# A fused decoder-layer kernel: modulation chunks in pairs, selection products one chunk behind, rows through GpSimd, unread products in TensorE's waits

**Profiler page.** One profiled execution on the slowest core, in us unless ns is written; L12 is line 12 of the kernel. 1 busy time (PEld: TensorE's weight loads), 2 busy tenths in 40 slices (PEclk: granted clock), 3 DMA queues, 4 the chain that ended last, 5 costly groups with the idle time before them and its releaser, 6 DMA issues.

```text
span 1196.8 us, 22083 instructions
## 1 busy us (share of the span) xinstructions
PE 1145.1 (96%) x8994; PEld 1009.9 (84%) x8994; DVE 678.7 (57%) x1511; ACT 402.5 (34%) x793; POOL 92.5 (8%) x138
## 2 busy tenths in 40 slices
PE   5699999998899999999999999999999999999998
PEld 4588887446487799999999877669999999999998
DVE  0635671753889877777886734364445454444440
ACT  3322233451367665565555523431010110100000
POOL 2000002001301710000000012100000000000000
PEclk8899999997999999999999999989999999999999
DMA  9596663011302021112224257532332333243340
GB/s 317 153 275 185 197 187 95 1 36 39 103 2 80 2 80 49 40 73 80 81 80 133 88 197 261 200 119 75 100 91 88 88 88 98 77 121 97 92 123 27
DMA packets 141502, 129.15 MB, mean 108 GB/s; under 512 B 17230, under 2 KB 135451, under 8 KB 139340
## 3 DMA queue, kind: packets, MB, share of 16 engines
q1 hardware_dynamic: 137356, 86.89, 24.7%
q0 software_dynamic: 4064, 41.11, 9.4%
HBM read 124.58 MB, written 3.41 MB: 107 GB/s over the span
## 4 chain that ended last, share of the span: by engine, by line
PE 83%; DVE 7%; DMA 3%; ACT 3%; issue 2%; SPq 1%; POOL 0%; ACTq 0%; DVEq 0%
PE psV L1216 21%; PE psV L963 14%; PE psA L1216 11%; PE psA L700 7%; PE psV L1084 3%; PE psV L900 2%; PE psV L924 2%; PE psA L943 2%; PE psV L656 2%; PE psV L762 2%; PE psA L1013 2%; PE psA L911 1%; DMA r<-cache_idx,rows_of 1%; PE psV L665 1%; DMA tok<-w_ada 1%
## 5 line engine op out<-in xcount | busy, mean ns | idle before, releaser
L963 PE MATMUL psV<-r_r,wide_r 128*128 128x260 f32 x1536 | 207.5, 288 | 3.5 <-DVE msk L2058 2.9
L963 PEld LDWEIGHTS psV<-r_r,wide_r 128*128 128x128 f32 x1536 | 190.4, 189 | 6.3 <-issue 3.6
L1493 ACT ACTIVATE wring<-psV 128x512 f32<-128x512 f32 x128 | 76.2, 597 | 91.8 <-PE psV L963 69.3
L1216 PE MATMUL psV<-qiz_r,wring_r 128*128 128x260 f32 x528 | 93.9, 283 | 0.0
L2059 DVE TENSOR_REDUCE msk<-wring 128x8 f32<-128x512 f32 x128 | 86.5, 676 | 0.0
L700 PE MATMUL psA<-wide_r,wring_r 128*128 128x260 f32 x432 | 79.8, 289 | 6.5 <-DVE hT_r L2298 6.4
L2257 DVE TENSOR_TENSOR wide<-wide,psV 128x520 f32<-128x520 f32 x22 | 15.3, 695 | 124.0 <-PE psV L1216 124.0
L1216 PEld LDWEIGHTS psV<-qiz_r,wring_r 128*128 128x128 f32 x528 | 76.2, 188 | 0.0
L1216 PE MATMUL psA<-qiz_r,wring_r 128*128 128x260 f32 x352 | 70.9, 283 | 0.0
L1216 PE MATMUL psA<-qiz_r,r_r 128*128 128x260 f32 x352 | 70.9, 283 | 0.0
L1216 PE MATMUL psA<-hT_r,r_r 128*128 128x260 f32 x352 | 70.8, 283 | 0.0
(11 more groups left out here) (526 smaller groups left out, 2581.6 us busy)
## 6 DMA issues: line engine op xcount, KB each, us to landing
wring<-w_ffn_in SPq DMA_DIRECT2D x44, 512.0 KB, 3.8
wide<-w_ada SPq DMA_DIRECT2D x11, 1024.0 KB, 6.6
wring<-w_ffn_out SPq DMA_DIRECT2D x16, 704.0 KB, 4.6
tok<-w_ada SPq DMA_DIRECT2D x9, 1024.0 KB, 7.7
wring<-w_in SPq DMA_DIRECT2D x24, 256.0 KB, 3.5
wring<-w_out SPq DMA_DIRECT2D x8, 512.0 KB, 6.7
wide<-w_out SPq DMA_DIRECT2D x2, 2048.0 KB, 8.6
wring<-w_in SPq DMA_DIRECT2D x20, 128.0 KB, 2.6
```

Source lines behind the costliest of these rows:

```text
L963: mm = pe.matmul(kx[m % 2][:, hf, :], w, wtab[:, b % 2, l, 2 * k + hf, :], start=(k == 0 and w is high and l == 0), stop=(k == 1 and w is ...
L1216: mm = pe.matmul(out[:, hf, 0:HT], w[:, k, :], x[:, hf * HT:(hf + 1) * HT], start=(k0 + k == 0 and x is xh and w is high), stop=(k0 + k == ...
L1493: A(sq2[m % 2].rearrange("p (x n) -> p x n", x=2), kx[m % 2][:, :, 0:256], ACT.Square).then_inc(kx_squared, 1)
```

**Timings so far.**

| | us |
|---|---|
| median of three runs | 1199.0 (1198.61 to 1200.11) |
| the profiled execution, its own time | 1198.61 |
| its span, first to last instruction | 1196.8 |
| what lies around the span | 1.8 |
| TensorE busy | 1145.1 |
| VectorE busy | 678.7 |
| ScalarE busy | 402.5 |
| GpSimd busy | 92.5 |

**Computes.**

```
mod = silu(c) @ w_ada + b_ada                 # w_ada 1024 x 6144: 9 rows of c
shift_m, scale_m, gate_m, shift_f, scale_f, gate_f = split(mod, 6)
h = x * rsqrt(mean(x * x) + eps) * g_norm_mix * (1 + scale_m) + shift_m
... = split(h @ w_in)                         # w_in 1024 x 2024
```

**Change tried.** Loads: chunks 0 to 7 come in pairs (`ada_col`): an even chunk brings 256 columns of scale_m, the next one the same columns of shift_m, so that two chunks finish two pieces of the hidden state. The eight chunks have slots that no early tile of w_in and no high part of the hidden state needs. SP's queue is mats, x, chunk 0, the selection matrix, chunks 1 to 3, then a wait (for the roots of the rows, `x_squared`, and the turned x), the first tile of w_in, chunks 4 to 7, three tiles, chunk 8, the constants, and then one tile and one chunk (n + 5) in turn. The rows of samples and condition, the gains and the bias are issued by GpSimd, 17 DMAs. GpSimd's two fills come later.

Norm: ScalarE squares and sums the rows of x before they are turned, with the sum in the same instruction (`row_squares`), takes one small root, VectorE one small reciprocal; five products by ones spread the result over the partitions (`spread_roots`), and VectorE multiplies it in (`norm_x`). VectorE, not ScalarE, takes the turned x out of PSUM.

Modulation: for each pair VectorE makes the gain and scales the samples (`pair_scale`), ScalarE scales the two prompt pieces (`scale_pair`), VectorE shifts the samples (`pair_shift`), ScalarE makes the high parts with the shift as bias (`high_pair`), VectorE the low parts (`pair_low`). The first three weight tiles get a high part each in a buffer of its own.

TensorE: `ada_turn(c - 1)` stands behind `ada_chunk(c)`, as before, but its result is now wanted at once; between the chunks 1 to 5 there are two products that nobody reads (`keep_busy`), further ones at the start; pieces 0 and 1 of the first tile stand behind chunk 6, and pieces 6 and 7 of the first two tiles after pieces 0 to 5 of the second.

The diff, cut to its core:

```diff
-ada_at = [wring[:, 0:2048], wring[:, 2048:4096], wflat[:, 0:2048], wflat[:, 2048:4096], r1[:, 5200:7248],
+ada_at = [r1[:, 1024:3072], r1[:, 3072:5120], wflat[:, 8320:10368], wflat[:, 10368:12416], r1[:, 5200:7248],
...
+ada_col = lambda c: (c // 2 + (0 if c % 2 else 4)) if c < 8 else c
...
-        sp.dma_start(aslot(c), wada[:, :, c * 256:(c + 1) * 256]).then_inc(ada_w[c if c < 8 else 6 + c % 2], 16)
-
-    ada_load(0)
-    ada_load(1)
...
-    sp.dma_start(gin[N_GAIN:N_GAIN + 48, :], row("b_ada")).then_inc(gain_loaded, 16)
-    ada_load(2)
-    sp.dma_start(sel[:], a["k_sel"]).then_inc(sel_loaded, 16)
-    for c in range(3, 8):
-        ada_load(c)
-    sp.dma_start(rope[:], a["k_rope"]).then_inc(const_loaded, 16)
...
+        sp.dma_start(aslot(c), wada[:, :, ada_col(c) * 256:(ada_col(c) + 1) * 256]).then_inc(ada_w[c if c < 8 else 6 + c % 2], 16)
...
+    ada_load(0)
+    sp.dma_start(sel[:], a["k_sel"]).then_inc(sel_loaded, 16)
+    for c in range(1, 4):
+        ada_load(c)
+    sp.wait_ge(x_squared, 6)
+    sp.wait_ge(a_full, 3)
+    sp.wait_ge(small_turned, 2)
+    win_load(0)
+    for c in range(4, 8):
+        ada_load(c)
+    for n in range(1, 4):
+        win_load(n)
+    ada_load(8)
+    constants()
+    for n in range(4, len(win_tiles)):
+        win_load(n)
         if n == 5:
             sp.dma_start(wuq, a["w_uq"][0].rearrange("(k p) h d -> p k (h d)", p=128)).then_inc(wres_loaded, 16)
             sp.dma_start(wukv[:], a["w_ukv"][0].rearrange("(k p) h d -> p k (h d)", p=128)).then_inc(wres_loaded, 16)
-        if n >= 4:
-            ada_load(n + 4)
-    for c in range(22, 24):
-        ada_load(c)
+        ada_load(n + 5)
+    ada_load(23)
...
+    def turn_gains():
+        pe.wait_ge(gain_loaded, 16 * 14)
+        pe.transpose(psV[:, 1, 1, 0:N_GAIN + 48], gin, ident[0:N_GAIN + 48, 0:N_GAIN + 48]).then_inc(small_turned, 1)
+
+    def spread_roots():
+        pe.wait_ge(eps_set, 4)
+        for t in range(4):
+            pe.matmul(rps[:, t * 128:(t + 1) * 128], ones, diag[:, t, :], start=True, stop=True, skip_group_check=True)
+        pe.matmul(rps_s, ones[0:NB, :], diags, start=True, stop=True, skip_group_check=True).then_inc(small_turned, 1)
...
+    def project(wn, n, ks):
...
+            pe.wait_ge(in_split, wn)
+        high, low = pieces(winhigh_of(wn - 1)), pieces(winlow[(wn - 1) % 4])
+        for kk in ks:
+            if wn <= 2 and kk % 2 == 0:
+                pe.wait_ge(h_split, 3 * (kk // 2 + 1))
+            for w, x in ((high, hT_hi), (high, hT_lo), (low, hT_hi)):
+                for hf in range(2):
+                    mm = pe.matmul(sa(n)[:, hf, 0:HT], w[:, kk, :], x[:, kk, hf * HT:(hf + 1) * HT],
+                                   start=(kk == 0 and w is high and x is hT_hi), stop=(kk == KD - 1 and w is low),
+                                   skip_group_check=True)
+        return mm
+
+    def keep_busy(n, out, w, x):
+        for _ in range(n):
+            pe.matmul(out, w, x, start=True, stop=True, skip_group_check=True)
+
+    pe.wait_ge(eps_set, 2)
+    keep_busy(5, sa(0)[:, 0, 0:256], r1[:, 8000:8128], r1[:, 8000:8256])
+    pe.wait_ge(in_loaded, 16)
+    two = mats[:, 0:2, :].rearrange("p a n -> p (a n)")
+    turn_x(0)
+    keep_busy(1, sv(0)[:, 0, 0:256], ones, two)
+    turn_x(1)
+    turn_cond()
+    turn_x(2)
+    turn_samples()
+    turn_x(3)
+    pe.wait_ge(a_free, 2)
+    keep_busy(2, sa(1)[:, 0, 0:256], ones, two)
+    pe.wait_ge(small_taken, 2)
...
-    for c in range(8):
+    tile0, tile1 = A_proj[0][0], A_proj[0][1]
+    ada_chunk(0)
+    spread_roots()
+    turn_gains()
+    pe.wait_ge(small_taken, 3)
+    pe.wait_ge(a_free, 3)
+    for c in range(1, 8):
         ada_chunk(c)
-        if c >= 1:
-            ada_turn(c - 1)
-        if 1 <= c <= 4:
-            for k in range(2 * c - 2, 2 * c):
-                pe.wait_ge(sq_written, k + 1)
-                for hf in range(2):
-                    mm = pe.matmul(sa(A_SS)[:, hf, 0:HT], ones, sqx[:, k, hf * HT:(hf + 1) * HT],
-                                   start=(k == 0), stop=(k == KD - 1), skip_group_check=True)
-            if c == 4:
-                mm.then_inc(a_full, 1)
+        ada_turn(c - 1)
+        if c == 6:
+            project(1, tile0, (0, 1))
+        elif c < 6:
+            keep_busy(2, sa(tile1)[:, 1, 0:256], ones, xT[:, 0, 0:256])
     ada_turn(7)
+    project(1, tile0, (2, 3, 4, 5))
+    project(2, tile1, (0, 1, 2, 3, 4, 5))
...
-    for k in range(KD):
-        A(sqx[:, k, :], xT[:, k, :], ACT.Square).then_inc(sq_written, 1)
-    act.wait_ge(eps_set, 1)
-    act.wait_ge(a_full, A_SS + 1)
-    A(halves(sd[:, 0, :]), sa(A_SS)[:, :, 0:HT], ACT.Sqrt, scale=1.0 / D, bias=epsc[:]).then_inc(a_free, 1)
...
+    def row_squares(j):
+        act.wait_ge(in_w[j], 16)
+        act.wait_ge(x_squared, 1 + j)
+        A(rowdump, xtok[:, j, :], ACT.Square, accum_out=rowsq[:, j:j + 1]).then_inc(x_squared, 1)
...
+    A(rowdump[0:NB], xsam, ACT.Square, accum_out=rowsq[0:NB, 4:5]).then_inc(x_squared, 1)
+    A(stat[0:1, 0, 0:1], epsc[0:1], ACT.Sqrt)
+    row_squares(0)
+    row_squares(1)
+    act.wait_ge(small_turned, 1)
+    A(cT[:, :, 0:9], psV[:, 1, 1, 0:72].rearrange("p (k n) -> p k n", k=KD), ACT.Identity).then_inc(small_taken, 1)
+    row_squares(2)
+    row_squares(3)
+    act.wait_ge(x_squared, 5)
+    A(rowsq, rowsq, ACT.Sqrt, scale=1.0 / D, bias=epsc[:]).then_inc(x_squared, 1)
+    act.wait_ge(small_turned, 3)
+    A(xT[:, :, SEQ:T], psV[:, 1, 0, 0:64].rearrange("p (k n) -> p k n", k=KD), ACT.Identity).then_inc(small_taken, 1)
+    act.wait_ge(small_turned, 5)
+    A(gT[:], psV[:, 1, 1, 0:N_GAIN + 48], ACT.Identity).then_inc(small_taken, 1)
+
...
+    def scale_pair(i):
+        act.wait_ge(x_normed, 2 * i + 2)
+        act.wait_ge(scale_in, i + 1)
+        for k in (2 * i, 2 * i + 1):
+            A(hT[:, k, 0:SEQ], hT[:, k, 0:SEQ], ACT.Identity, scale=amod[:, 0, k, 0:1]).then_inc(hT_scaled, 1)
+
+    def high_pair(i):
+        act.wait_ge(hT_scaled, 2 * i + 2)
+        act.wait_ge(shift_in, i + 1)
+        A(hT_hi[:, 2 * i:2 * i + 2, SEQ:T], hT[:, 2 * i:2 * i + 2, SEQ:T], ACT.Identity).then_inc(h_high, 1)
+        for k in (2 * i, 2 * i + 1):
+            A(hT_hi[:, k, 0:SEQ], hT[:, k, 0:SEQ], ACT.Identity, bias=modT[:, k, 0:1]).then_inc(h_high, 1)
+
+    scale_pair(0)
+    high_pair(0)
+    scale_pair(1)
     win_high(0)
+    high_pair(1)
+    scale_pair(2)
+    high_pair(2)
+    scale_pair(3)
     win_high(1)
-    act.wait_ge(hT_done, 1)
-    A(hT_hi[:, :, SEQ:T], hT[:, :, SEQ:T], ACT.Identity).then_inc(h_high, 1)
-    for k in range(KD):
-        act.wait_ge(hT_scaled, k + 1)
-        A(hT_hi[:, k, 0:SEQ], hT[:, k, 0:SEQ], ACT.Identity, bias=modT[:, k, 0:1]).then_inc(h_high, 1)
-    act.wait_ge(zeroed, 2)
+    high_pair(3)
+    win_high(2)
...
+    for j in range(4):
+        if j == 2:
+            v.wait_ge(small_turned, 2)
+        else:
+            v.wait_ge(a_full, A_XT[j] + 1)
+        src = (sv(0) if j == 2 else sa(A_XT[j])).rearrange("p b n -> p (b n)").rearrange("p (k n) -> p k n", k=KD)
+        v.tensor_copy(xT[:, :, j * 128:(j + 1) * 128], src).then_inc(eps_set if j == 2 else a_free, 1)
+    v.wait_ge(x_squared, 6)
+    link(v.reciprocal(rowsq, rowsq))
+    v.wait_ge(in_loaded, 16)
+    for t in range(4):
+        v.tensor_scalar(diag[:, t, :], ident, rowsq[:, t:t + 1], None, ALU.mult)
+    v.tensor_scalar(diags, ident[0:NB, 0:NB], rowsq[0:NB, 4:5], None, ALU.mult).then_inc(eps_set, 1)
...
+    def norm_x(k):
+        v.tensor_tensor(hT[:, k, 0:SEQ], xT[:, k, 0:SEQ], rps, ALU.mult).then_inc(x_normed, 1)
+
+    def pair_scale(i):
+        p = slice(2 * i, 2 * i + 2)
+        v.wait_ge(ada_done, 2 * i + 1)
+        link(v.scalar_tensor_tensor(amod[:, 0, p, :], modT[:, 8 + 2 * i:10 + 2 * i, :], 1.0,
+                                    gT[:, p].unsqueeze(2).broadcast_to([128, 2, 9]), ALU.add, ALU.mult))
+        v.tensor_tensor(hs[:, p], hs[:, p], amod[:, 0, p, 1:9], ALU.mult).then_inc(scale_in, 1)
+
+    def pair_shift(i):
+        p = slice(2 * i, 2 * i + 2)
+        v.wait_ge(ada_done, 2 * i + 2)
+        v.wait_ge(scale_in, i + 1)
+        v.tensor_tensor(hs[:, p], hs[:, p], modT[:, p, 1:9], ALU.add).then_inc(shift_in, 1)
+
+    def pair_low(i):
+        p = slice(2 * i, 2 * i + 2)
+        v.wait_ge(shift_in, i + 1)
+        v.wait_ge(h_high, 3 * i + 1)
+        v.tensor_tensor(hT_lo[:, p, SEQ:T], hs[:, p], hT_hi[:, p, SEQ:T].bitcast(F32), ALU.subtract).then_inc(h_split, 1)
+        for x in range(2):
+            k = 2 * i + x
+            v.wait_ge(h_high, 3 * i + 2 + x)
+            v.scalar_tensor_tensor(hT_lo[:, k, 0:SEQ], hT[:, k, 0:SEQ], modT[:, k, 0:1], hT_hi[:, k, 0:SEQ].bitcast(F32),
+                                   ALU.add, ALU.subtract).then_inc(h_split, 1)
...
+    link(v.tensor_tensor(hs, xT[:, :, SEQ:T], rps_s.unsqueeze(1).broadcast_to([128, KD, NB]), ALU.mult))
+    norm_x(0)
+    norm_x(1)
+    v.wait_ge(small_taken, 3)
...
-    for c in range(8):
```

(76 more changed lines are left out.)

179 lines of the change are left out of this document (76 added, 103 removed).

**Outcome.** The kernel now needs 1.2% less time.

The changed kernel took 1182.43 us (median of 4 runs, 1180.29 to 1189.92), the kernel before 1198.85 beside it: a ratio of 0.988 with a 95% interval of 0.9849 to 0.9912, faster by 16.4 us. The profiled execution took 1180.58, its span is 1178.8 where before's was 1196.8: 18.0 us against the 17.8 forecast. Over the fifteen executions of these three series the median is 1185.0; four lie within the forecast's own 1178 to 1184, and two above 1189 (1189.92 and 1190.34). So two things want an explanation: why the sum held, and what moves the other executions.

What follows compares the result with a forecast made beforehand. TensorE, busy 96% of the span, was taken as the bound, with gain only in the start: 16.1 us up to chunk 8 plus 1.7 at chunk 9, 1198.6 - 17.8 = 1180.8 us; own range 1178 to 1184, wider range 1176 to 1189.

Steps and rivals of the forecast that it cites:

- Chunk 7's load: On SP's queue: landing forecast at 37.9 us, the middle between 37.25 and 38.55; before, it landed at 37.05.
- Both dips: SP's queue at 260 GB/s from 8 to 10 us and 282 from 14 to 18, around short rows; worth 1.3 us.
- The start: Chain from rows through squares, roots and gains to chunk 5, ending at 33.8 us; counted as hidden behind loads.
- the allowance of 5 us: Time allowed for GpSimd's row transfers to land, against 1.6 to 3.6 us for stores; called generous.
- the slack of 1.1 us: Before chunk 6: TensorE through chunk 5 at 33.8 us, chunk 6's load landing at 34.9.
- Just hidden: The start's chain counted as covered by the loads, nothing in the sum; without cover, up to 3 us.
- From chunk 7 to chunk 8: Instruction-by-instruction stretch from 37.9 us to tile 3's end at 57.2, where chunk 8 follows; gain 16.1 us.
- rival 4: VectorE and ScalarE fall behind, pairs pile up behind chunk 7: one late 1183.8, all four 1192.8; chance 0.05 beyond forecast's range.
- Chunk 9: Behind chunk 8: loaded ahead of two large weights, so its wait of 1.69 us goes; counted as 1.7.
- rival 2: Projections become bound by loads, gain given back at chunk 10 or behind; at most 6.4 us, 1187.2; chance 0.11.
- Rival 1: Cold TensorE, low clock after short waits behind chunk 7; about 4 us, 1184.8; chance 0.14.
- Rival 3: GpSimd's queue late: each us the gains come after 21.4 us is lost; up to 1206.4; chance 0.06.

Runs made afterwards that it cites:

- run 3: Changed kernel with the rows of condition, samples, gains and bias back on SP's queue: 1183.24 us, ratio 0.9889 to the kernel before.
- run 1: The changed kernel again, no edit: median 1185.0 us, ratio 0.9898 to the kernel before.
- run 9: The changed kernel once more, no edit, on another chip: median 1187.83 us, ratio 0.9887 to the kernel before.
- run 2: Changed kernel with all 18 unread products left out: 1187.58 us, ratio 0.9905 to the kernel before.
- run 10: Changed kernel with seven unread products ahead of chunk 0 instead of two, and none between the chunks: 1183.05 us, ratio 0.9877 to the kernel before.
- run 4: Changed kernel with chunks 0 to 7 unpaired, in column order again: 1189.82 us, ratio 0.9924 to the kernel before.
- run 5: Kernel before, with chunks 8 to 23 loaded one place earlier on SP's queue: 1197.03 us, ratio 1.0013 to the kernel before.
- run 6: Changed kernel with GpSimd issuing the 14 gain rows only behind the squares: 1193.14 us in one execution, kernel before 1196.24.
- run 7: Changed kernel with seven unread products ahead of chunk 0 instead of two: 1180.83 us, ratio 0.9873 to the kernel before.
- run 8: Changed kernel with the gains' turn ahead of chunk 0, samples' copy earlier, three unread products behind chunk 0: 1180.55 us, ratio 0.9875 to the kernel before.
- run 11: run 7 with projection pieces moved into the waits for loads, and some high and low parts made earlier: 1180.32 us, ratio 0.984 to the kernel before.
- run 12: run 8 and run 11 together, with three unread products behind chunk 0 instead of seven ahead: 1179.34 us, ratio 0.9838 to the kernel before.

**Why the prediction held, point by point.**

- **Chunk 7's load.** 37.63 against 37.9 (37.25 to 38.55). Both dips went with the rows; run 3, with the rows back, has the second one and a part of the first, and chunk 7 lands 1.0 us later. The prediction took a rule (the Trainium skill, "DMA: Bandwidth & Descriptors", Issuing engines are not separate DMA queues: another issuing engine saves only the time of issuing) as one by which the dips would stay; the trace has them gone. Whether SP's time for issuing or the sharing of the transfer engines made them isn't told apart, so no run contradicts the rule itself.
- **The start.** Several terms were off, and their errors cancelled in part. The last row landed at 8.52, not 7.4: GpSimd's first issue began at 1.29 and not at 0.75, and the row took 5.95 from its issue, so the allowance of 5 us was not generous. Chunk 1 started at 22.0, not 20.3: chunk 0 began 0.5 us late and took 1.72 us for 1.07 as the clock fell, the roots' products and the gains' turn took 2.6 for 2.3 at a clock of 0.61, and ScalarE's copy of the gains, for which chunk 1 waits 0.33, was not in the sum. The chunks came every 2.51 us, not 2.7. TensorE was ready for chunk 6 at 34.6 (33.8 forecast) and its weights landed at 22.96 + 11.66 = 34.62 (34.9 forecast): of the slack of 1.1 us nothing was left. That the profiled execution meets the forecast to 0.2 us is therefore luck in part. "Just hidden" was right only while the clock was full, as runs 1 and 9 show: 2.8 and 4.5 us later at chunk 8.
- **From chunk 7 to chunk 8.** Forecast 57.2 - 37.9 = 19.3 us; 19.08 to 19.11 in seven of the profiles. Runs 2 and 10, in which chunk 7 itself still ran at half the clock, have 19.97 and 19.96. This term was worked out instruction by instruction. TensorE's one wait in it, for VectorE's low part of the second weight tile, was in the forecast, and no pair is late, so rival 4 is out.
- **What carries the 16.5 us at chunk 8.** Run 4 gives 6.6 us to the pairing and run 3 1.0 to the rows. The other 9 us or so belong to the new norm, the buffers and the new order of the engines' programs together; no run takes these apart.
- **Chunk 9.** The wait is gone; run 5 has the term alone, 1.77 against 1.7. Chunks 10 and 11 (73.77 and 81.61) don't wait either: rival 2 is out.
- **Rival 1** had the mechanism and put it in the wrong place. The clock was 1.00 from 40 to 57 in the first profile and in runs 1 and 9; it was low from 18 us on, behind TensorE's wait for ScalarE ahead of chunk 0. From 18 to 20 us it is 0.50 to 0.68 in the six profiles that have a wait of 2.00 us or more there (changed, 1, 2, 4, 6 and 9), and 1.00 in the five that fill or split it (7, 8, 10, 11 and 12). The prediction named the low clock at the start and up to 3 us for it, in the range, but counted nothing in the sum. The rival's price of 4 us lies between the 2.8 and 4.5 that runs 1 and 9 paid, and its 1184.8 close to the median of the fifteen executions.
- **Rival 3** priced late gains at 1 us per us. Run 6 paid 15.5 for 8.2: the slope is nearer 2, since the clock is lost with the wait.
- **The end.** All of the start's gain is there at the end: 16.5 at chunk 8, 18.25 at chunk 9 (82.02 - 63.77), 18.0 in the span; this is one execution of each kernel, and behind chunk 8 an execution adds 1119.0 to 1125.6 us. One place where executions differ is a stage of products of eight columns that starts at 253 us (at 271 in the kernel before, whose low clock thus lies not only in the first 60 us). Over 16 us, from 4.9 us behind its first product, the clock is 0.50 in four of the fourteen profiles (changed, runs 2, 4 and 9), whose rest is 1122.0 to 1125.6, and 0.61 or 0.62 in the other ten, with 1119.0 to 1123.5. What decides there, and why the start's clock falls for 3 us in one execution and for 14 in another, stays open.

**What to carry to other kernels.**

Work out the stretch that is bound by instructions step by step, and forecast the gain at a milestone right behind it; compare kernels there too, when executions differ by more than the edit is worth. Price a wait of TensorE by its length and by the clock that it takes from what follows. A wait that can't go is best filled with work that is needed anyway (run 11), and only then with products that nobody reads: where the clock fell in spite of them, they made a chunk take 4.73 us instead of 3.26 (runs 6 and 2).

**What the runs showed of the hardware.**

- TensorE's clock fell to 0.50 while it worked without a pause: 4.00 of 4.00 us from 252 to 256, from 253 on in products of eight columns, then 14.89 of 16.00 at 0.50 from 258 to 274. It fell in this stage in all fourteen profiles. It also fell early in runs 6, 9, 11 and 12, to 0.50 from 12 to 14 us with TensorE busy for 2.00 of 2.00 us.
- Two unread products of 256 columns between chunks made the difference between a clock of 1.00 and 0.50 from 26 to 40 us (runs 7 and 10), though TensorE worked for 1.61 of the 2.03 us from chunk 2 to chunk 3 without them.
- GpSimd's transfers landed in 4.7 to 6.0 us beside SP's full queue, where stores took 1.6 to 3.6 in a quiet one. The Trainium skill, "DMA: Bandwidth & Descriptors", Anatomy of one DMA, gives about 2.0 us and the bytes at 436 GB/s, an estimate of 2.1 us for 32 KB; the 5.95 us of the sample rows decide.
